# The samples' scan steps set between the first tile's, the gate projection moved into the scan, and scaled copies made on ScalarE

**Profiler page.** One profiled execution on the slowest core, in us unless ns is written; L12 is line 12 of the kernel. 1 busy time (PEld: TensorE's weight loads), 2 busy tenths in 40 slices (PEclk: granted clock), 3 DMA queues, 4 the chain that ended last, 5 costly groups with the idle time before them and its releaser, 6 DMA issues. The chain is left out here.

```text
span 2389.8 us, 22905 instructions
## 1 busy us (share of the span) xinstructions
PE 1700.4 (71%) x7437; PEld 748.8 (31%) x7437; DVE 1565.4 (66%) x3812; ACT 279.9 (12%) x694; POOL 1342.8 (56%) x1496
## 2 busy tenths in 40 slices
PE   7999799493546666178778586786867765656678
PEld 4577567333401100022334133361225210001112
DVE  2388776999887984952634998878966466433311
ACT  2133211001100000011201111111112000000000
POOL 0011653355667777765665456754545547777774
PEclk9999899696777666589899797897878876899999
DMA  4331247399999999999999999999999999999997
GB/s 165 119 129 71 96 166 267 140 399 405 421 419 419 419 419 420 420 400 421 420 420 420 400 401 404 420 421 410 422 416 407 411 422 393 419 420 420 420 407 305
DMA packets 217239, 853.87 MB, mean 357 GB/s; under 512 B 25248, under 2 KB 27360, under 8 KB 201120
## 3 DMA queue, kind: packets, MB, share of 16 engines
q0 software_dynamic: 184320, 671.17, 69.3%
q1 hardware_dynamic: 32800, 181.23, 19.1%
HBM read 840.03 MB, written 12.17 MB: 357 GB/s over the span
## 5 line engine op out<-in xcount | busy, mean ns | idle before, releaser
L2141 DVE SCALAR_TENSOR_TENSOR arena<-arena,banks 128x1024 f32<-128x1024 f32 x640 | 764.7, 1219 | 417.6 <-DMA arena<-peer_u,arena 410.8
L1077 PE MATMUL banks<-arena 128*32 128x512 f32 x2560 | 688.5, 705 | 375.1 <-DMA arena<-peer_v,arena 370.3
L2491 POOL DMA_INDIRECT arena<-peer_u,arena x640 | 606.8, 948 | 359.2 <-issue 156.0
L2491 POOL DMA_INDIRECT arena<-peer_v,arena x640 | 609.1, 952 | 324.5 <-issue 175.3
L1077 PEld LDWEIGHTS banks<-arena 128*32 128x32 f32 x2560 | 92.6, 116 | 852.7 <-DMA arena<-peer_v,arena 682.4
L885 PE MATMUL banks<-wring,uT 128*128 128x512 f32 (+3 forms) x448 | 206.0, 606 | 14.5 <-DMA wring<-o_blocks 6.8
L563 PE MATMUL banks<-cst,arena 128*128 128x128 f32 (+2 forms) x349 | 62.6, 335 | 175.0 <-DVE arena L2157 100.3
L639 PE MATMUL banks<-uT,wring 128*128 128x320 f32 x512 | 139.1, 433 | 0.0
L885 PEld LDWEIGHTS banks<-wring,uT 128*128 128x128 f32 (+1 forms) x448 | 74.9, 176 | 152.1 <-issue 145.0
L2423 POOL COPY arena<-arena 128x3 f32<-128x3 f32 x32 | 6.0, 188 | 205.2 <-ACT arena L1420 205.2
L563 PEld LDWEIGHTS banks<-cst,arena 128*128 128x128 f32 (+2 forms) x349 | 48.6, 173 | 221.9 <-issue 79.3
(11 more groups left out here) (272 smaller groups left out, 1899.6 us busy)
## 6 DMA issues: line engine op xcount, KB each, us to landing
wring<-query_blocks SPq DMA_DIRECT2D x40, 1024.0 KB, 8.4
wring<-in_blocks SPq DMA_DIRECT2D x24, 1024.0 KB, 6.9
wring<-q_blocks SPq DMA_DIRECT2D x18, 1024.0 KB, 11.0
wring<-out_blocks SPq DMA_DIRECT2D x16, 1024.0 KB, 7.9
wring<-ple_gate_blocks SPq DMA_DIRECT2D x12, 1024.0 KB, 8.3
arena<-peer_u,arena POOLq DMA_INDIRECT x640, 11.4
arena<-peer_v,arena POOLq DMA_INDIRECT x640, 11.1
out_sample_ssm<-arena SPq DMA_DIRECT2D x16, 512.0 KB, 4.0
```

Source lines behind the costliest of these rows:

```text
L1077: mm = pe.matmul(sums(t, at, half), place_of(t, at), rows_buf[:, k, half * 512:(half + 1) * 512], start=at < spots(t), stop=False, skip_gr ...
L2141: dve.scalar_tensor_tensor(rows_buf[:, k, :], rows_buf[:, k, :], 1.0, u_now, ALU.mult, ALU.mult, accum_out=pact[:, n % 2, at:at + 1]).then ...
L2491: pool.indirect_dma_start(rows_buf[:, k, :], None, tables[kind], bass.IndirectOffsetOnAxis(ap=rows, axis=0))\
```

**Old kernel.**

| | us |
|---|---|
| median of 3 runs (2391.97 to 2395.09) | 2392.15 |
| the profiled execution's own time | 2391.57 |
| its span | 2389.8 |
| busy: TensorE | 1700.4 |
| busy: VectorE | 1565.4 |
| busy: GpSimd | 1342.8 |
| busy: ScalarE | 279.9 |
| first gather of expert rows issued at | 472.86 |

**Task.**

```python
zxbcdt = u @ w_in                         # z 2048 | xbc 4096 | dt 32 columns
xbc, new_buf = causal_conv(xbc, conv_buf, conv_w, conv_b)
xbc = silu(xbc)                           # xs (32 heads x 64), bm, cm (8 groups x 128)
dt = softplus(dt + dt_bias); a = -exp(a_log)
# per chunk of 128 prompt tokens, or the 8 tokens of one sample sequence:
cum = cumsum(dt * a); decay = exp(where(causal, cum_t - cum_s, -inf))
y = (c @ b.T * decay) @ (xs * dt)  +  (c @ h) * exp(cum)
h = h * exp(cum[-1]) + b.T @ (tail * xs * dt)      # tail = exp(cum[-1] - cum)
y = (y + d_skip * xs) * silu(z)           # then rmsnorm per group, and @ w_out
# after it, per token: the top 16 of 128x128 keys in 8 heads, then
# u.(row of expert_u) and coef * (row of expert_v) over 128 experts a token
```

**Change tried.**

- The order of the scan is (tile 0, tile 2) in turn for each of 8 groups, and then tile 1's 8 steps.
- The gate's projection (12 pieces, a tile by 512 columns each) is no longer done ahead of xbc: two pieces are done ahead of the scan's first step, the others behind its steps 0 to 12. Its weights are loaded after those of xbc; ScalarE's tanh and VectorE's product for them move with it.
- ScalarE makes the three scaled copies, in twelve activations of 64 columns with a scale per partition, in place of three operations of GpSimd. VectorE makes the product dt times tail once, for all tiles.
- The buffers are laid out anew: the prompt's state (hT) and the samples' (hnew) no longer share memory, and seven of the gathers' slots are free of anything that tile 1's steps use.
- Tile 0's output projection follows steps 16 and 17, its queries 19 to 22; 10 of the 20 pieces of its first choice of experts are done ahead of the scan's end, where it was 12.

```diff
-        plan_project("z", I["in_blocks"], KD, D_INNER)
         for n in range(CONV_DIM // 512):
             for half in range(2):
                 plan_weight(("xbc", n, half), I["in_blocks"][D_INNER // 512 + n, half])
+        plan_project("z", I["in_blocks"], KD, D_INNER)
         plan_project("out", I["out_blocks"], 16, D)
...
-        xs = [area(11264, D_INNER), area(11264 + D_INNER, D_INNER), area(29440, D_INNER)]
-        btok = area(17408, 3, 1024)
-        T0 = 20480
+        xs = [area(11264, D_INNER), area(29504, D_INNER), area(11264 + D_INNER, D_INNER)]
+        btok = [area(17216, 1024), area(28480, 1024), area(18240, 1024)]
+        Z_OF = (0, 2, 1)
+        T0 = 19264
...
-        bm = area(T0 + 6656, 2, 4, 128)
-        dxs = area(T0 + 8192, 2, 256)
...
+        hnew = area(19264, 2, 4, 256)
+        ctm = area(21312, 2, 8, 64)
+        bm = area(22336, 2, 4, 128)
+        seg_l = area(24384, 2, 4, 128)
+        dec = area(25408, 2, 512)
+        xdt = area(26432, 2, 256)
+        xdtt = area(26944, 2, 256)
+        yt = area(27456, 2, 256)
+        dxs = area(27968, 2, 256)
+        cbm = area(16384, 2, 128)
+        hT = u[:, 1:3, :].rearrange("p s (a c) -> p (s a) c", c=256)
+        h0 = [v.rearrange("p (b c) -> p b c", b=4) for v in (u[:, 0, :], gain[:, 0, :], area(15360, 1024), area(23360, 1024))]
+        EARLY_SLOTS = 7
         da_of = bm[0:64, 0, 0:2, :].rearrange("p a c -> p (a c)")
...
+        GATE_TURNS = {-1: ((0, 0), (0, 2)), 0: ((0, 1),), 1: ((1, 0),), 2: ((1, 2),), 4: ((1, 1),), 5: ((2, 0),), 6: ((2, 2),),
+                      8: ((2, 1),), 9: ((3, 0),), 10: ((3, 2),), 12: ((3, 1),)}
+
+        SCAN = [(t, g) for g in range(GROUPS) for t in (0, 2)] + [(1, g) for g in range(GROUPS)]
+
         def step_of(t, g):
-            return t * GROUPS + g
+            return SCAN.index((t, g))
...
+            def gate_tile(n, t):
...
+                acc = claim(pe, ("z", n, t))
...
                     w = weight(pe, ("z", n, half), ("z", n, 2))
...
+                    for k in range(4):
+                        kk = half * 4 + k
+                        for c in range(1 if t < 2 else 2):
+                            out, cols = (acc, w[:, k, :]) if t < 2 else \
+                                (acc[64 * c:64 * c + 64, 0:256], w[:, k, 256 * c:256 * c + 256])
+                            mm = pe.matmul(out, uT[:, kk, OFF[t]:OFF[t] + ROWS[t]], cols, start=(kk == 0), stop=(kk == KD - 1))
+                mm.then_inc(*full(("z", n, t)))
+
+            def gate_turn(n):
+                for piece in GATE_TURNS.get(n, ()):
+                    gate_tile(*piece)
...
-            gate_block(0)
-
-            for n in range(1, 4):
-                gate_block(n)
-
...
                 pe.wait_ge(*dve_done.at(("m", t, g)))
-                pe.wait_ge(*pool_done.at(("xdt", t, g)))
+                pe.wait_ge(*act_done.at(("xdt", t, g)))
...
+                if n == 15:
+                    turn_rows(0)
+                    ring[0] = 6
+                if n in (16, 17):
+                    for part in range(4):
+                        out_part(n - 16, part)
+                if n == 17:
+                    ring[0] = NB
+                if n == 18:
+                    turn_rows(2)
+                if n == 19:
                     pe.wait_ge(*sk_in.at(0))
                     norm_transposes("ffn0", (0,))
-                if 1 <= g < 5:
-                    first_queries(g - 1)
-                if g in (2, 3, 5):
-                    first_scores((0, 1, None, 2)[g - 2])
+                if n in (21, 22):
+                    first_scores(n - 21)
+                if 19 <= n < 23:
+                    first_queries(n - 19)
 
...
-            for n in range(3 * GROUPS):
-                if n + 1 < 3 * GROUPS:
-                    scan_front(*divmod(n + 1, GROUPS))
-                scan_back(*divmod(n, GROUPS))
-                if n % GROUPS == 0 and n > 0:
-                    turn_rows(n // GROUPS - 1)
-                if n == 2 * GROUPS - 1:
-                    out_block(0)
-                if n >= 2 * GROUPS:
-                    after_sample_turn(n - 2 * GROUPS)
-            turn_rows(2)
+            gate_turn(-1)
+            for n in range(len(SCAN)):
+                if n + 1 < len(SCAN):
+                    scan_front(*SCAN[n + 1])
+                scan_back(*SCAN[n])
+                gate_turn(n)
+                after_step(n)
+            turn_rows(1)
+            first_scores(2)
             first_scores(3)
...
             load_state(0)
+            sp.wait_ge(*u_ready.at(("mix0", 2)))
             load_state(1)
-            store_final(0)
-            sp.wait_ge(*full_at(("state", 1, 7)))
             load_state(2)
+            load_weights(sp, load_index[("z", 2, 0)])
+            sp.wait_ge(*pool_done.at(("newrow", CONV_BLKS - 1)))
+            sp.dma_start(O["new_conv"], newT).then_inc(*newst_out.mark("all", 16))
+            sp.wait_ge(*dve_done.at("scan_area"))
             load_state(3)
-            store_final(1)
-            load_weights(sp, load_index[("out", 0, 0)] + 8)
             for g in range(8):
                 for blk in (2 * g, 2 * g + 1):
                     if blk + 4 < 16:
                         load_state(blk + 4)
                     store_state(blk)
-                if g < 5:
-                    load_weights(sp, load_index[("out", 0, 0)] + 12 + 2 * g)
+                if g % 2 == 0:
+                    load_weights(sp, load_index[("z", 3, 0)] + g)
+            load_weights(sp, load_index[("query0", 2, 0)])
+            store_final(0)
+            load_weights(sp, load_index[("query0", 2, 0)] + 4)
+            store_final(1)
...
+            def gate_tanh_turn(turn_n):
+                for n, t in GATE_TURNS.get(turn_n, ()):
...
+                    tp, gp = SCAN[n - 2]
+                    act.wait_ge(*full_at(("state", tp, gp) if tp < 2 else ("hupd", 2 * gp + 1, 1)))
+                for j in range(4):
+                    src, cols = xs[t][:, g * 256 + 64 * j:g * 256 + 64 * j + 64], slice(64 * j, 64 * j + 64)
+                    act.activation(xdt[:, x, cols], src, ACT.Copy, scale=dt[:, t, 4 * g + j:4 * g + j + 1])
+                    ins = act.activation(xdtt[:, x, cols], src, ACT.Copy, scale=dt_tail[:, t, 4 * g + j:4 * g + j + 1])
+                s(ins, act_done, ("xdt", t, g))
+                for j in range(4):
+                    src, cols = xs[t][:, g * 256 + 64 * j:g * 256 + 64 * j + 64], slice(64 * j, 64 * j + 64)
+                    ins = act.activation(dxs[:, x, cols], src, ACT.Copy, scale=d_bc[:, 4 * g + j:4 * g + j + 1])
+                s(ins, act_done, ("dxs", t, g))
+
+            act.wait_ge(*dve_done.at("dt_tail"))
             decay_exp(0)
-            for n in range(3 * GROUPS):
-                (t, g), x = divmod(n, GROUPS), n % 2
+            scale_tokens(0)
+            for n in range(len(SCAN)):
+                (t, g), x = SCAN[n], n % 2
                 R = ROWS[t]
-                if n + 1 < 3 * GROUPS:
+                if n + 1 < len(SCAN):
                     decay_exp(n + 1)
-                if t == 2:
-                    after_sample_turn(g)
+                    scale_tokens(n + 1)
+                gate_tanh_turn(n - 1)
                 act.wait_ge(*dve_done.at(("gated", t, g)))
-                s(act.activation(yt[0:R, x, :], z[0:R, t, g * 256:(g + 1) * 256], ACT.Square,
+                s(act.activation(yt[0:R, x, :], z[0:R, Z_OF[t], g * 256:(g + 1) * 256], ACT.Square,
                                  accum_out=gvar[0:R, t, g:g + 1]), act_done, ("gsq", t, g))
+                after_step(n)
+            take_score(0, 0, 2)
             take_score(0, 0, 3)
 
             def finish_select(l, t):
...
+            for t in range(3):
+                dve.wait_ge(*freed(("cum", t)))
+            s(dve.tensor_tensor(dt_tail, dt, ex[:, :, 32:64], ALU.mult), dve_done, "dt_tail")
+            decays(1)
+            block_rows(0)
             mix(0)
-            for n in range(3 * GROUPS):
-                t, g = divmod(n, GROUPS)
+            for n in range(len(SCAN)):
+                t, g = SCAN[n]
                 R, x = ROWS[t], n % 2
-                if 2 * GROUPS <= n + 2 < 3 * GROUPS:
+                if n + 2 < len(SCAN) and SCAN[n + 2][0] == 2:
                     decays(n + 2)
-                if n + 1 < 3 * GROUPS:
+                if n + 1 < len(SCAN):
                     mix(n + 1)
-                if n == 2 * GROUPS - 1:
-                    block_rows(0)
                 if t == 2 and g + 1 < GROUPS:
                     block_rows(g + 1)
+                if n == 15:
+                    scale_rows(0)
+                if n == 16:
+                    scale_rows(2)
...
-                if n == 2 * GROUPS:
-                    add_to_h("out", 0, 0, 0)
+                gate_silu_turn(n - 1)
                 if n >= 2:
-                    dve.wait_ge(*act_done.at(("gsq", (n - 2) // 8, (n - 2) % 8)))
```

(126 more changed lines are left out.)

68 lines of the change are left out of this document (21 added, 47 removed).

**After the run.** Run time went up by 1.1%.

The changed kernel took 2420.82 us (median of 4 runs, 2415.79 to 2424.1) where the kernel before took 2392.06 us in the runs beside it: ratio 1.0107, with a 95% interval of 1.0091 to 1.0122. It is slower by 1.1%.

What follows compares the result with a forecast made beforehand. Nothing is saturated in the scan; the first gather's time sets the end, with VectorE and DMA full afterwards. -73 + 15 = -58 us, about 10 us of it lost to VectorE: 2392 - 48 = 2344 us, range 2318 to 2376.

Steps and rivals of the forecast that it cites:

- the gate's 73 us of matmuls: Ahead of the scan: the gate's 72.8 us of matmuls are removed, so convolution and scan start about 73 us earlier.
- what the gathers are late by is carried to the kernel's end: From the first gather on: whatever it moves by, the kernel's end should move by nearly all of it.
- the new length of the scan's stretch: Scan to first gather: about 240 us in place of 225, with TensorE's work about 220 and some 20 of waits.
- 58 sooner: First gather: -73 us ahead of the scan and +15 us inside it, so 58 us earlier.
- The term for the choice of experts: VectorE when it fills up: two more pieces of choosing left, taking about 10 us of the first gather's gain.
- ScalarE's copies: In the scan: the scaled copies on ScalarE, idle for most of it, should cost nothing on the path.
- The strongest way to the other side: Scan: gate's work stays serial, twelve activations add 1 us to each of 24 steps, 2416 us; chance of slower 0.07.

**Why the prediction was wrong.**

The prediction was 2344 us (2318 to 2376); measured were 2420.8 us where the kernel before took 2392.1.

What held: the gate's 73 us of matmuls left the stretch ahead of the scan, and the scan began 70 us sooner, at 187.7 instead of 258.0 us. And what the gathers are late by is carried to the kernel's end: the 71st gather was 27.4 us late, and the 641st 27.7 us.

**The step that failed is the new length of the scan's stretch**: "the stretch takes about 240 us in place of 225", with TensorE's work at a clock nearer 1.0 and some 20 us of waits. From 10 us ahead of the scan's first matmuls to the first gather it was 224.9 us and became 301.1: 76 us more, where the prediction allowed 15. So the first gather came 6.0 us later (-70 + 76) and not 58 sooner. Both halves of the estimate failed. TensorE's busy time in the stretch went from 169 to 248 us, where about 220 was expected, at a granted clock of 0.86 (a gate matmul took 529 ns, and 497 ahead of the scan before). And its idle time hardly fell, from 56 to 53 us where 20 was expected. The prediction had looked at the idle time of the stretch, and not at who would free the banks that the new work takes.

A gate piece stands in TensorE's program ahead of the next step's scores, for which VectorE now waited 83 us. The Trainium skill, PSUM — Partial Sum Buffer, section Engine vs sequencer instructions, says that matmuls start and complete in program order, and the trace agrees: in one step the scores' matmuls start at 208.16 us, behind the last matmul of the gate piece that began at 201.29 us. But the order alone isn't what failed. With the gate ahead of xbc TensorE idled for 27.5 us of the first 16 steps' 100; with the gate's pieces in them, as here, but their banks freed sooner, it idled for 8.1 of 141.5 us. So the pieces can fill idle time in these places; as written, waits for a bank took the place of the old gaps.

**The main cause of the measured outcome** is how the gate's banks are given back. The tanh of a piece stood in ScalarE's program behind the next step's exp and twelve scaled copies, VectorE's product behind the next step's mask and decay work. So TensorE stood 24.7 us at the samples' state updates for a bank, and its granted clock, with these gaps repeated, was 0.88 in the first 16 steps. With only those two things issued first, and the same work, the kernel took 2388.96 us, ratio 0.9979 to the kernel before instead of 1.0107: the waits fell to 0.0, the clock rose to 0.96, and the scan ended 31 us sooner. With the banks freed so, the gate's move is worth about 24 us (2413.45 us with the gate ahead of xbc, 2388.96 with it inside); as written it lost about 7, which is near the noise. That is still far from 58, as 72 us of gate matmuls then lengthen the scan by 46 us, against 70 saved ahead of it.

**The term for the choice of experts was too small, and it is the second cause.** The prediction took "about 10 us" for two pieces of choosing more. By place it was eight: before, 10 of the 20 pieces were made ahead of the last gated product, after only 2, since tile 0's projection, norm and queries had gone into tile 1's steps. From that product to the first dot product it took 39.8 us instead of 17.9, and the delay grew from 6.0 us at the first gather to 27.4 us at the 71st: 21 us. From the last gated product to the 71st gather it was 121.2 us before, and 147.8 to 148.1 us in all six kernels that made the whole choice late. The kernel before with the choice put as late had a scan 15.9 us shorter, without the choice in it, and lost only 0.25%. In the changed kernel, leaving out the ten pieces made beside the gathers gave back 21 us. This term stands also where the banks are freed first: there the scan ends 31 us sooner than in the kernel before, but the 71st gather comes only 3.8 us sooner, and that kernel is only 0.2% faster.

**ScalarE's copies** were said to "cost nothing on the path". They did cost something, by standing ahead of the tanh: with the copies back on GpSimd the scan ended 9.5 us sooner and the kernel took 2414.7 us (in the times this gain is near the noise). But that is a matter of order, not of the copies. With the gate out of the scan, ScalarE's copies gave 2413.5 us, and GpSimd's 2428.6 us, because GpSimd's small copy for the samples then waited behind them and held TensorE for 22.9 us.

**The strongest way to the other side**, as I put it, was 2416 us, with all of the gate's work serial and 24 us from the small activations. The time came close to 2420.8 by luck. As written the gate's work did lengthen the scan by all of its time, but the rest wasn't a longer chain at each step: tile 1's steps took as long with GpSimd's copies as with ScalarE's (100.5 and 99.1 us). It was waits for a bank at seven steps, 24.7 us in all, and 27 us of late choice behind the scan.

What stays open: with the gate ahead of xbc the kernel is still slower than the kernel before by 0.75%, and the late choice alone costs that one 0.25%. The rest is a scan of 202.4 us where the kernel before with the late choice has 192.2. It belongs to the new order of steps with its layout, of which TensorE idles 27 us of the first 100; it was not split further. Nor was it tried to put the choice back to its old place in the changed kernel, or to free the bank by the tanh alone or by the product alone.

**What to carry to other kernels.**

Work moved into "idle time" of an engine fills it only as far as nothing behind it has to wait for what it holds: here the same 72 us of matmuls, at the same places, lengthened the scan by 76 us, and by 46 us once their banks were freed first. Add up what the engine does between two waits, not its busy share over the stretch. And a piece that takes a buffer from a shared ring must be finished first by every engine behind it: its tanh and its product go ahead of the next step's work, or the ring stops the engine that the piece was meant to keep busy. When one thing's chain is put off, see what stands at its end, and whether the engine there is already full.

**What the runs showed of the hardware.**

- Freeing the gate's bank sooner gave more than the waits themselves: 16.7 us of idle time and 13.6 us of busy time, as the granted clock of the first 16 steps went from 0.88 to 0.96, both means between the levels of 1.2 and 2.4 GHz. In the changed kernel a gate piece of 16 matmuls took 7.03 us at 201.29 us, with no wait ahead of it, and 8.83 us at 216.18 us, one matmul group behind a gap of 3.17 us.
- Twelve activations of 64 columns took 3.1 us (209.96 to 213.1 us): each shows 0.33 us, but one starts 0.24 us after the other. The Trainium skill, ScalarE: Activation LUTs, section What ACT_TABLE_LOAD costs, gives 186 ns and 0.833 ns an element for an activation with immediate operands, about 93 ns more for a pointer operand, and an overlap of about 93 ns back to back. An estimate from these figures, for 64 elements and one pointer operand, is 0.33 us for each and 0.24 us from start to start, and the trace agrees with both.
